# One set of lag products for the S5 matrices, a later ninth panel, one-hot products in halves, and a tail spread over four engines

**Trace summary.** One profiled execution on the slowest core, in us unless ns is written; L12 is line 12 of the kernel. 1 busy time (PEld: TensorE's weight loads), 2 busy tenths in 40 slices (PEclk: granted clock), 3 DMA queues, 4 the chain that ended last, 5 costly groups with the idle time before them and its releaser, 6 DMA issues.

```text
span 682.1 us, 9039 instructions
## 1 busy us (share of the span) xinstructions
PE 623.1 (91%) x3577; PEld 389.9 (57%) x3577; DVE 298.5 (44%) x438; ACT 201.9 (30%) x384; POOL 103.9 (15%) x139
## 2 busy tenths in 40 slices
PE   1789999999999899999999999989999999779894
PEld 0257888877766577766887788634444443223331
DVE  5799878436326476333774927600000000000026
ACT  5378824332434113112001216022212222122312
POOL 6890000002001221001000000211111112110101
PEclk9989999999999899999999999899999999898998
DMA  9953030279665557665263967899999999999972
GB/s 366 426 189 100 41 123 18 110 264 371 274 234 219 186 182 299 246 247 216 66 242 121 404 255 293 345 360 424 414 421 420 418 421 419 420 419 423 376 278 92
DMA packets 30701, 190.03 MB, mean 279 GB/s; under 512 B 5867, under 2 KB 6639, under 8 KB 15556
## 3 DMA queue, kind: packets, MB, share of 16 engines
q1 hardware_dynamic: 21444, 168.55, 61.7%
q0 software_dynamic: 7920, 18.18, 7.5%
q10 hardware_dynamic: 1296, 2.73, 1.0%
HBM read 183.19 MB, written 16.40 MB: 293 GB/s over the span
## 4 chain that ended last, share of the span: by engine, by line
PE 73%; DMA 18%; SPq 3%; DVE 3%; issue 1%; ACT 1%; POOL 0%; DVEq 0%; ACTq 0%; POOLq 0%
PE bank L535 36%; DMA weights<-in_p_up 11%; PE bank L899 10%; PE bank L929 5%; DMA weights<-in_p_ada 4%; PE bank L633 3%; PE bank L513 2%; PE bank L484 2%; PE bank L544 2%; SPq L1131 1%; PE bank L621 1%; SPq L1090 1%; DMA working<-in_p_ada 1%; PE bank L603 1%; PE bank L588 1%
## 5 line engine op out<-in xcount | busy, mean ns | idle before, releaser
L535 PE MATMUL bank<-parts,parts 128*128 128x512 f32 x1080 | 258.0, 398 | 0.7 <-DVE parts L1662 0.7
L535 PEld LDWEIGHTS bank<-parts,parts 128*128 128x128 f32 x1080 | 201.3, 188 | 54.0 <-issue 5.9
L1990 DVE TENSOR_TENSOR working<-working,bank 128x256 f32<-128x256 f32 x16 | 6.7, 421 | 191.0 <-ACT working L1445 191.0
L899 PE MATMUL bank<-weights,working 128*64 128x512 f32 x320 | 73.3, 605 | 5.6 <-DMA weights<-in_p_up 5.5
L899 PEld LDWEIGHTS bank<-weights,working 128*64 128x64 f32 x320 | 26.4, 140 | 50.1 <-issue 44.4
L1676 DVE TENSOR_TENSOR parts<-weights,parts 128x4096 fp32r<-128x4096 f32 (+1 forms) x10 | 40.0, 3999 | 32.0 <-ACT parts L1261 31.8
L899 PE MATMUL bank<-working 128*64 128x512 f32 x192 | 44.7, 613 | 3.8 <-DMA working<-in_p_up 3.7
L929 PE MATMUL bank<-weights,working 128*64 128x512 f32 x176 | 40.3, 598 | 6.2 <-issue 4.5
L1464 ACT ACTIVATE working<-bank,working 128x512 f32<-128x512 f32 x32 | 20.3, 683 | 58.1 <-PE bank L929 58.1
L1445 ACT ACTIVATE working<-bank 128x256 f32<-128x256 f32 x16 | 6.1, 383 | 96.9 <-PE bank L899 96.9
L1261 ACT CAST parts<-weights 128x4096 fp32r<-128x4096 f32 x9 | 32.6, 3627 | 6.0 <-DMA weights<-in_p_in 3.7
(11 more groups left out here) (303 smaller groups left out, 717.8 us busy)
## 6 DMA issues: line engine op xcount, KB each, us to landing
weights<-in_p_up SPq DMA_DIRECT2D x18, 2048.0 KB, 24.1
weights<-in_p_in SPq DMA_DIRECT2D x11, 2048.0 KB, 10.8
weights<-in_p_down SPq DMA_DIRECT2D x10, 2048.0 KB, 19.4
working<-in_p_up SPq DMA_DIRECT2D x8, 2048.0 KB, 22.6
working<-in_p_ada SPq DMA_DIRECT2D x12, 1024.0 KB, 6.8
working<-in_p_down SPq DMA_DIRECT2D x10, 1024.0 KB, 22.1
weights<-in_p_ada SPq DMA_DIRECT2D x4, 2048.0 KB, 19.0
working<-in_p_up SPq DMA_DIRECT2D x8, 1024.0 KB, 25.4
```

What stands on the lines that cost most here:

```text
L535: ins = mm(o[:, :], x[:, k, 128 * t:128 * t + 128], w[:, k, lo:lo + 512], start=k == 0 and n == 0, stop=k == kt - 1 and n == 2)
L899: ins = mm(ps[2 + u][64 * e:64 * e + 64, :], xgT[:, u, k, 64 * e:64 * e + 64], up_places[place][e][:, o_:o_ + 512], start=k == 0, stop=k = ...
```

**Starting point.**

| what | value |
|---|---|
| median of 3 | 681.33 us (681.0 to 683.7) |
| profiled execution | 683.86 us, span 682.1 us, mean granted clock 0.983 |
| TensorE / VectorE / ScalarE / GpSimd busy | 623.1 / 298.5 / 201.9 / 103.9 us |
| HBM traffic | 293 GB/s over the span, 419 to 425 GB/s in most slices from 442 us on |
| last expert product ends | 658.20 us |
| last reciprocal root starts (GpSimd) | 675.45 us |

**Computes.**

```python
def s5_mixer(u, ...):                      # 32 groups of 16 channels, 64 complex states each
    ab, bb = discretise(...)               # diagonal A-bar, B-bar
    x = scan(ab * x + bb @ u)              # over the frames of each stream
    y = re(C @ x) + d * u
    z = gelu(y); return z * sigmoid(z @ w_glu + b_glu)

def layer(x, c):
    n = modulate(rmsnorm(x), ...)
    u, q, k, v, g, gate_a, gate_b = split(n @ w_in)
    y_a = s5_mixer(u) @ w_s5_out
    y_b = (retention(q, k, v, s0) * silu(g)) @ w_ret_out
    x = x + gt1 * ((sigmoid(gate_a) * y_a + sigmoid(gate_b) * y_b) @ w_out)
    n2 = modulate(rmsnorm(x), ...)
    # router: best of 4 groups, best 2 of its 8 experts per token; 32 experts, 384 tokens
    x = x + gt2 * sum_over_two_experts(weight * ((silu(n2 @ w1) * (n2 @ w3)) @ w2))
    return rmsnorm(x, final_norm)
```

**Modification.**

`within_chunks` and its four banks go; one set of 32 products gives every lag once, ScalarE copies it, four transposes turn it, and six ScalarE copies with shifted partitions write `toep`, whose zeros GpSimd sets. ScalarE takes `u_out(3)` before `leading_parts(("in", 2))`. The load of `("in", 9)` waits for the second load into `s0[0]`. The third tile's transposes and logits come earlier among the router's, and the one-hot products are made tile by tile in halves, the last two of them inside the first expert's `up`. In the tail GpSimd multiplies by the final norm and ScalarE by the reciprocal root for two tiles; VectorE sums the pairs of rows for two tiles and takes half of the third.

```diff
-            def within_chunks(a):
+            def lag_products():
+                pe.wait_ge(S["ct_negated"], 1)
+                pe.wait_ge(S["bst_ready"], 4)
+                o = turn("lags", 0)
+                for a in range(4):
+                    for r in range(2):
+                        for q in range(4):
+                            i = 4 * a + q
+                            ins = mm(o[32 * q:32 * q + 32, 128 * a:128 * a + 128], (ctpad[:, 0], cneg)[r][:, i, :],
+                                     bst[:, r, i].rearrange("p m c -> p (m c)"), start=r == 0, stop=r == 1, skip_group_check=True)
+                filled(ins, "lags")
+            def lag_transposes():
+                copied(pe, "lags")
+                transposes("lagT", [(128 * a, 128, 128, lagT[:, 128 * a:128 * a + 128]) for a in range(4)], 3)
+            def y_sum(a):
                 if a == 0:
+                    copied(pe, "lagT")
+                    pe.wait_ge(S["toep_zeroed"], 3)
                     pe.wait_ge(S["pq_ready"], 4)
-                    pe.wait_ge(S["bd_ready"], 1)
-                    pe.wait_ge(S["zero_ready"], 1)
-                o = turn(("T", a), a)
-                mm(o[:, :], zero, high1_words[:, 0:512], start=True, stop=False, skip_group_check=True)
-                for q in range(4):
-                    i = 4 * a + q
-                    for r in range(2):
-                        for m in range(LC):
-                            ins = mm(o[32 * m:32 * m + 32, 128 * q + 32 * m:128 * q + 128], bd[:, r, i, :],
-                                     pq[:, r, i, 0:LC - m, :].rearrange("p l c -> p (l c)"), start=False,
-                                     stop=q == 3 and r == 1, skip_group_check=True)
-                filled(ins, ("T", a))
-            def y_sum(a):
-                copied(pe, ("T", a))
...
             b_transposes(3, 8)
-            within_chunks(0)
+            lag_products()
             chunk_inputs(0)
-            for a in range(1, 4):
-                within_chunks(a)
+            lag_transposes()
...
             logits(2)
             back_to_rows(2)
+            norm_transposes(1, (4, 5))
             logits(0)
-            norm_transposes(1, (4, 5))
-            back_to_rows(0)
             filled(logits(1), "router")
-            back_to_rows(1)
+            for t in range(T - 1):
+                back_to_rows(t)
...
-            stay_busy(3)
-            def first_by_channel(c):
+            stay_busy(2)
+            def first_by_channel(c, t):
                 for k in range(4 * c, 4 * c + 4):
-                    for t in range(T):
-                        ins = mm(ps[c][:, 128 * (k % 4):128 * (k % 4) + 128], n2r[:, t, 128 * k:128 * k + 128], first_rows[:, t, :],
-                                 start=t == 0, stop=t == T - 1)
+                    ins = mm(ps[c][:, 128 * (k % 4):128 * (k % 4) + 128], n2r[:, t, 128 * k:128 * k + 128], first_rows[:, t, :],
+                             start=t == 0 and k % 4 == 0, stop=t == T - 1, skip_group_check=True)
                 return ins
...
-            pe.wait_ge(S["first_ready"], T)
-            filled(first_by_channel(0), "first")
+            for t in range(T):
+                pe.wait_ge(S["first_ready"], t + 1)
+                ins = first_by_channel(0, t)
+            filled(ins, "first")
+            first_by_channel(1, 0)
             pe.wait_ge(S["cval_ready"], 3)
             o = turn("slots", 7)
             for j in range(2 * T):
                 ins = mm(o[:, 0:META * PAIRS], soh[:, j, :], cval[:, j].rearrange("p c w -> p (c w)"),
                          start=j == 0, stop=j == 2 * T - 1)
             filled(ins, "slots")
-            first_by_channel(1).then_inc(S["tr_done"], 1)
...
                             if isinstance(i, int) and i == 0:
+                                first_by_channel(1, 1)
+                                first_by_channel(1, 2).then_inc(S["tr_done"], 1)
                                 pe.wait_ge(S["xgT_ready"], 2)
...
-                if t == 0:
-                    pe.wait_ge(S["rows_summed"], 1)
+                if t < T - 1:
+                    pe.wait_ge(S["rows_summed"], t + 1)
                 else:
                     pe.wait_ge(S[f"ys_in{t}"], 16)
-                for k in range(1 if t == 0 else 2):
-                    ins = mm(ps[SUMS[2 * t + hf]][:, :], ident, ys[:, t, k, half], start=False, stop=t == 0 or k == 1)
+                for k in range(1 if t < T - 1 else 2):
+                    ins = mm(ps[SUMS[2 * t + hf]][:, :], ident, ys[:, t, k, half], start=False, stop=t < T - 1 or k == 1)
                 ins.then_inc(S["y_summed"], 1)
             for t in range(T):
-                last_rows(t, 0)
-            last_rows(0, 1)
-            other_rows(0, 0)
-            other_rows(0, 1)
-            last_rows(1, 1)
-            for hf in range(2):
-                other_rows(1, hf)
-            last_rows(2, 1)
-            for hf in range(2):
-                other_rows(2, hf)
+                for hf in range(2):
+                    last_rows(t, hf)
+                for hf in range(2):
+                    other_rows(t, hf)
...
                 if key == ("in", 9):
                     sp.wait_ge(S["oT_ready"], 4)
                     sp.wait_ge(S["hf_out"], 16)
+                    sp.wait_ge(S["s0_in0"], 32)
                 if key == ("in", 2):
                     multiplied(sp, ("BT", 7))
-                    sp.wait_ge(S["bd_ready"], 1)
+                    multiplied(sp, "lags")
...
+            run(A_(cneg, ctpad[:, 1], ACT.Copy, scale=-1.0), "ct_negated")
...
-            def toep_out(a):
-                if a == 0:
-                    act.wait_ge(S["rot_ready"], 1)
-                o = multiplied(act, ("T", a))
-                run(cp(toep[:, 4 * a:4 * a + 4, :].rearrange("p q c -> p (q c)"), o[:, :]), frees=("T", a))
+            def lags_out():
+                o = multiplied(act, "lags")
+                run(cp(lagT, o[:, :]), frees="lags")
+            def toep_out():
+                act.wait_ge(S["rot_ready"], 1)
+                o = multiplied(act, "lagT").rearrange("p (i c) -> p i c", c=32)
+                for out, lo, n, shift in ((3, 0, 128, 0), (2, 0, 32, 32), (2, 32, 32, 32), (2, 64, 32, 32), (1, 0, 64, 64), (0, 0, 32, 96)):
+                    ins = cp(toep[lo:lo + n, :, 32 * out:32 * out + 32], o[lo + shift:lo + shift + n])
+                    if out:
+                        run(ins)
+                    else:
+                        run(ins, frees="lagT")
...
+            lags_out()
             decays(0)
             u_out(2)
-            for a in range(4):
-                toep_out(a)
+            toep_out()
+            u_out(3)
             leading_parts(("in", 2))
-            u_out(3)
...
-            modulate2(0)
+            modulate2(0, 0, 2)
             squares(1, 1)
+            modulate2(0, 2, 4)
+            late_norm(1)
             rows_back(2)
-            late_norm(1)
-            modulate2(1)
+            modulate2(1, 0, 4)
...
+            def normed(t):
+                act.wait_ge(S["times_norm"], 2 * t + 2)
+                act.wait_ge(S["row_rstd"], 1 + T + t + 1)
+                run(A_(yout[:, t, :], yout[:, t, :], ACT.Copy, scale=stat[:, 57 + t:58 + t]), "yout_ready")
+            squares3(0, 0)
+            squares3(0, 1)
+            squares3(1, 0)
+            normed(0)
+            squares3(1, 1)
+            for hf in range(2):
+                squares3(2, hf)
+            normed(1)
...
-            run(nc.vector.tensor_copy(bd, bst[:, :, :, LC - 1, :]), "bd_ready")
...
-            run(tt(zero, high1[:, 0, 0:128], high1[:, 0, 0:128], SUB), "zero_ready")
...
+            def summed(t):
+                dve.wait_ge(S[f"ys_in{t}"], 16)
+                run(tt(ys[:, t, 0, :], ys[:, t, 0, :], ys[:, t, 1, :], ADD), "rows_summed")
+            summed(0)
+            gated(0, 0)
+            summed(1)
+            gated(0, 1)
             gated(1, 0)
             mean_square(0)
             gated(1, 1)
-            normed(0, 0, D)
             gated(2, 0)
             mean_square(1)
             gated(2, 1)
-            normed(1, 0, D)
+            run(tt(yout[:, T - 1, 512:D], x2[:, T - 1, 512:D], fnorm[:, 512:D], MUL), "last_by_norm")
             mean_square(2)
-            run(tt(yout[:, T - 1, 512:D], x2[:, T - 1, 512:D], fnorm[:, 512:D], MUL), "last_by_norm")
-            normed(2, 0, 512)
+            dve.wait_ge(S["row_rstd"], 1 + T + T)
+            run(stt(yout[:, T - 1, 0:512], x2[:, T - 1, 0:512], stat[:, 56 + T:57 + T], fnorm[:, 0:512], MUL, MUL), "last_ready")
...
+            multiplied(pool, "lags")
+            for lo, n, cols in ((32, 32, slice(0, 32)), (64, 64, slice(0, 64)), (96, 32, slice(64, 96))):
+                run(nc.gpsimd.memset(toep[lo:lo + n, :, cols], 0.0), "toep_zeroed")
...
+                    for hf in range(2):
+                        cols = slice(512 * hf, 512 * hf + 512)
```

(2 more changed lines are left out.)

**After the run.** The kernel now needs 1.6% more time.

The changed kernel takes 692.11 us, the median of 4 runs (690.51 to 694.66), against 682.52 us (681.0 to 683.95) for the kernel before, timed beside it: a ratio of 1.0156 with a 95% interval of 1.0124 to 1.0189. It is slower by about 10 us. Its profiled execution took 692.15 us, with a span of 690.4 us and a mean granted clock of 0.975, where the kernel before had 682.1 us and 0.983.

A forecast was written before the change was run, and what follows sets the result against it. TensorE was taken to bound the first 540 us, and weight loading the expert loop from 545 us. Terms of +2 (S5), -3 (ninth panel), -4 (router) and -2 (tail) summed to about -7 us: 674.5 us, range 668.5 to 679.

The forecast's parts named there:

- +2 us in S5: First lag product to first `y_sum`: halved products save some 6.6 us, but TensorE stalls about 9; net cost some 2 us.
- -3 at the ninth panel: Retention heads: the panel's 2 MB no longer share queues with retention states, so most of TensorE's 3.1 us wait goes.
- -4 at the router: Router into first `up`: logits about 1.5 us sooner, 2.75 us of one-hot products moved away; 4 us gained in the sum.
- -1.5 to -2 in the tail: Tail: two full-row normalisations leave VectorE, root about 2.5 us sooner, less nearly 1 us delay; 1.5 to 2 us gained.
- the way to a slower kernel: After S5: `states(1)` delay runs through `states(2)` and `states(3)`, stalls some 5 us each, weight queue still filling; about 685 us.
- the 4 to 5 foretold: Router: with first products started tile by tile, `h_half`, which restarts the weight stream, comes 4 to 5 us sooner.
- nearly 1: Tail: GpSimd's four products delay VectorE's last reciprocal root by nearly 1 us, against about 2.5 us brought forward.

**Why the prediction was wrong.**

The prediction was 674.5 us, in a range of 668.5 to 679, from +2 us in S5, -3 at the ninth panel, -4 at the router and -1.5 to -2 in the tail. Measured were 692.11 us. The main cause is a loss in three places that the change touches or shifts: TensorE's 9.58 us wait in S5 and the low clock behind it (+6.25 us in the trace), the later load of the ninth panel (about 5 us when it alone was taken back, by the medians), and a 2.74 us wait at the start of the tail (+3.1 us there), which comes and goes with the number of TensorE's products ahead of it. With ScalarE's order and the early load put back and 97 small products added, which fill S5's wait and make up for the shorter code, the kernel took 680.88 us, a ratio of 0.9995 to the kernel before; the three take 1.0156 to 0.9995, about 11 us, and leave nothing of the loss.

**S5: the mechanism was right, the price was not.** That ScalarE's `u_out(3)`, 4.15 us of copies, ahead of the second panel's high part would hold up `states(1)`, and that TensorE would stall some 9 us and resume between 89 and 91 us, happened almost to the us: 9.58 us, resumed at 90.18, where the kernel before stood at 87.08. That is 3.1 us of the loss, within what its 89 to 91 us imply. The step that failed is the term of +2 us: it took the work behind the stall at its old duration. In the trace the granted clock was 0.50 in 83 to 94 us and 0.81 in 94 to 100, where the kernel before had 1.00; the eight products of `chunk_inputs(2)` took 3.70 us where `chunk_inputs(3)` later took 1.76, and the next group of 24 split products 6.77 instead of 5.60. That is 3.1 us more, and S5 came out at +6.25 us, not +2. Filling the wait with 97 small products, with the waiting itself unchanged, held the clock at 1.00 and gave 2.8 us back; restoring ScalarE's order gave 4.7 us back in S5 and 4.2 us by the medians. The Trainium skill, in "TensorE: Matmul & The Clock Gate", Part 1 (The HAM clock gate), says that the clock is at 1.2 GHz unless recent activity has released it to 2.4 GHz; the trace agrees, with 0.50 behind the wait and 1.00 with products in it.

**Halving the lag products also made the wait longer.** With the old order on ScalarE a wait of 4.8 us was still there, and the same slow products behind it, since TensorE arrives sooner at banks that come free no earlier. The halving is a gain only together with the earlier release and the clock held up: with the old order alone S5 took 32.61 us, with the wait filled alone 34.46, with both 29.64, against 31.02 before the change. What was feared as the way to a slower kernel, that the delay runs on through the later scans as further stalls, did not happen: `chunk_inputs(3)` ran at 108.54 us in 1.76 us without a wait.

**The ninth panel: the sign was wrong.** The prediction took the wait of 3.1 us for retention states as the price of sharing queues with the panel, and the delay of the panel as its end. The panel has to be loaded all the same, and one head later the queues carry the same traffic: a store of 7.39 us and a load of states of 4.86 us, and TensorE waits 3.2 us there. The later load alone, added to the kernel before, cost 2.6 us (685.15 us, ratio 1.0038, interval 1.0011 to 1.0065); taken out of the changed kernel it gave 0.73%, about 5 us. In the traces of before and after the wait only changes its place, and the heads take 56.2 us in both; so the loss is shown by the medians, and its place is not. Why the early load then ran with no wait for states in the changed kernel, with 2.3 us in the kernel with three things put back, and with 3.1 us in the kernel before, is open: the transfers meet at other times in each, and no run varied that alone.

**The router: the earlier release was real and bought nothing.** `h_half` came 2.6 us sooner, counted from the first product with `w_out` (64.3 instead of 67.0 us), against the 4 to 5 foretold. But the one-hot products that left the router now run inside the first `up`, where they take 2.00 us, and that `up` ends at 70.7 instead of 70.5 us. The last `up` of the stream starts 268.1 us behind the same product instead of 268.4: 0.3 us gained of 4. The failed step is to count an earlier release of one half as an earlier start of the whole stream. That the later loads were held by the end of the same `up` (`h_done`, for which every second of them waits) is argued from the code and the traces; it has no run of its own.

**The tail: the edits gained 1.0 us, and a wait that the kernel before did not have took 2.1 to 4.1.** The prediction had 1.5 to 2 us gained from work moved off VectorE, and no new wait; the wait is the step that failed. In the kernel with 97 products in S5's wait, and no wait here, the tail took 22.9 us, against 23.9 before, so the shared work was worth 1.0 us. The last reciprocal root came forward by 0.6 us there, not by 1.5 (16.7 us behind the last expert product instead of 17.25): three of VectorE's instructions took 0.92, 1.21 and 1.11 us beside GpSimd's products and take 0.69, 0.69 and 0.16 in the old tail, by these rows an estimated 1.7 us, where the prediction set nearly 1. In the changed kernel it took 27.0: TensorE waits 2.74 us behind the last expert product for nothing that the profile shows and in the profiled execution then runs at a granted clock of 0.53, where the first four records of the tail's products take 3.51 us that take 1.98 without the wait. The wait is the lasting part: with the old order in S5 and with the early panel it was there, but the clock behind it was full (1.96 and 1.95 us), and the tail took 25.0 and 25.4 us. The wait is there with the tail's old code (2.48 us), with the old order in S5 (2.5 us) and with the early panel (2.8 us). It is gone in both kernels that have 97 more of TensorE's products ahead of the experts, whether they stand in S5 or partly at the start, and it is in neither trace with the old, longer S5 program. In the four traces with the wait, one packet of instructions is on the queues within a microsecond of its begin; in the four without it the packet comes 2 to 3 us behind the last expert product, while TensorE works on. So the shorter S5 program, not the tail's code, made it. How is inferred: between the last expert product and the tail TensorE's program branches over a loop for further expert passes, and the code behind that branch would have moved to a place that had to be fetched when TensorE got there. Where the fetched block begins was not seen. The Trainium skill, in "Runtime: NRT & Kernel Launch", Instruction fetch mechanics, says that code is fetched ahead in sequence, in blocks, and that a taken branch to code outside the blocks held must wait for a fetch; the trace is in keeping with that, with a wait of 2.74 us and a packet beside it.

**What the pieces add up to.** The traces' differences are single executions: +6.25 us in S5, 0.0 at the heads, +3.1 in the tail, -1.0 for the two stretches between, +8.3 in all. Against the prediction's terms (+2, -3, -4 and -2) S5, the heads, the router and the tail miss by some 4, 3, 4 and 5 us, 16 of the 17.6 us between forecast and measurement. The effects put back one by one do not add up so: by the medians the old order gave 0.61%, the early panel 0.73% and the 97 products 0.85%, some 15 us, where the three together gave 11. They differ most at the heads, which the early panel alone brought to 50.70 us and all three together to 53.66. The gap in the tail alone, without touching S5 or its clock, was not run; its size is read from the traces.

**What to carry to other kernels.**

Price a new stall of the matmul engine as the wait plus the slow clock behind it: here 9.58 us of waiting brought another 3.1 us, and 97 small products in the wait gave 2.8 of them back. Before moving a load away from one collision, look in the trace for what it will meet instead: here it met the next head's store and load of states. After any edit that changes an engine's instruction count, look for new "issue" waits far behind it, here 580 us on and behind a branch, before blaming the code that stands there.

**What the runs showed of the hardware that was not expected.**

- A wait of 2.5 to 2.8 us appeared some 580 us behind the edit that made it; in one of the four traces that have it TensorE's granted clock was 0.53 in the 3.5 us behind it, in the others it was full.
- Small products keep the clock: 97 products with 128 x 32 weights and 48 columns, 8.43 us of them, and then `chunk_inputs(2)` at 2.03 us instead of 3.70.
- VectorE is held beside GpSimd in the tail. The timeline of the kernel after:

```profile
671.42 0.69 DVE L2050 TENSOR_TENSOR working<-working,weights 128x512 f32<-128x512 f32 x1
...
675.81 1.20 DVE L2050 TENSOR_TENSOR working<-working,weights 128x512 f32<-128x512 f32 x1
677.05 0.16 DVE L2055 SCALAR_TENSOR_TENSOR working<-working 128x1 f32<-128x1 f32 x1
...
677.97 0.69 DVE L2050 TENSOR_TENSOR working<-working,weights 128x512 f32<-128x512 f32 x1
...
680.41 1.10 DVE L2055 SCALAR_TENSOR_TENSOR working<-working 128x1 f32<-128x1 f32 x1
...
675.20 1.27 POOL L2270 TENSOR_TENSOR weights<-working 128x512 f32<-128x512 f32 x1 [0.70 <-DVE working L2050]
...
678.00 3.50 POOL L2270 TENSOR_TENSOR weights<-working 128x512 f32<-128x512 f32 x2
```

The same addition takes 0.69 us alone (671.42) and 1.20 us at 675.81, beside GpSimd's product of 675.20 to 676.47, and one of a single column goes from 0.16 to 1.10 us beside GpSimd's products of 678.00 to 681.50. Not every one is held: the addition at 677.97 took 0.69 us beside the same products. With the tail's old code, where GpSimd makes no such product, all six additions take 0.69 us and all three of a single column 0.16. The Trainium skill, in the "GPSIMD Engine Reference", 1. Specifications, names SBUF interfaces that the two engines share, with contention for instructions of two SBUF inputs; the held rows agree, and the smallest instruction was held the longest in proportion.
